# Cached pages one key per partition, rope rows ahead of pages, first scores in the last head pair

**Trace summary.** How to read it: one execution, slowest core, us unless ns; L and a number is a source line. 1 busy time by engine, 2 the same in 40 slices (tenths; PEclk the granted TensorE clock), 3 DMA queues, 4 the chain that set the end, 5 groups by cost and what they waited for, 6 DMA issues and landing times. The chain is left out here.

```text
span 1581.4 us, 32270 instructions
## 1 busy us (share of the span) xinstructions
PE 1523.6 (96%) x11757; PEld 1382.7 (87%) x11757; DVE 933.9 (59%) x1723; ACT 551.8 (35%) x1188; POOL 281.4 (18%) x508
## 2 busy tenths in 40 slices
PE   8999999999996888899999999999999999999998
PEld 8988888888885565577899999999999999999996
DVE  5676666666665666537765554455555445555547
ACT  5465665555661222232242212130221213022136
POOL 2011011110144466100011202031120203112000
PEclk9999999999997989899999999999999999999999
DMA  6112111111134888643132012020201202020003
GB/s 230 42 41 55 41 40 37 29 39 37 32 94 135 222 223 223 174 131 110 40 94 68 28 52 66 27 66 13 66 28 52 66 27 66 13 66 29 24 27 121
DMA packets 124097, 117.75 MB, mean 74 GB/s; under 512 B 38879, under 2 KB 98461, under 8 KB 123856
## 3 DMA queue, kind: packets, MB, share of 16 engines
q1 hardware_dynamic: 116256, 94.66, 20.7%
q0 software_dynamic: 7296, 20.40, 4.7%
q10 hardware_dynamic: 432, 1.21, 0.2%
HBM read 106.08 MB, written 14.34 MB: 76 GB/s over the span
## 5 line engine op out<-in xcount | busy, mean ns | idle before, releaser
L2088 PE MATMUL banks<-act_hi,up_hi 128*128 128x352 f32 (+2 forms) x1040 | 335.8, 323 | 0.7 <-PEq L1659 0.7
L2090 PE MATMUL banks<-act_hi,up_lo 128*128 128x352 f32 (+2 forms) x1040 | 335.7, 323 | 0.0
L2089 PE MATMUL banks<-act_lo,up_hi 128*128 128x352 f32 (+2 forms) x1040 | 335.4, 323 | 0.0
L2088 PEld LDWEIGHTS banks<-act_hi,up_hi 128*128 128x128 f32 x1040 | 195.6, 188 | 1.0 <-issue 0.9
L2089 PEld LDWEIGHTS banks<-act_lo,up_hi 128*128 128x128 f32 x1040 | 195.8, 188 | 0.0
L2090 PEld LDWEIGHTS banks<-act_hi,up_lo 128*128 128x128 f32 x1040 | 195.6, 188 | 0.0
L2391 DVE TENSOR_TENSOR o_t<-o_t,banks 128x352 f32<-128x352 f32 x240 | 121.0, 521 | 95.2 <-PE banks L2090 95.0
L2370 DVE SCALAR_TENSOR_TENSOR conv_out<-conv_in,conv_now,conv_out 128x1072 f32<-128x1072 f32 x42 | 64.6, 1539 | 185.4 <-ACT conv_out L2244 185.4
L1103 DVE TENSOR_REDUCE neg_max<-banks 128x1 f32<-128x896 f32 (+7 forms) x128 | 96.7, 756 | 110.4 <-PE banks L875 109.3
L2088 PE MATMUL banks<-gated_hi,down_hi 128*128 128x352 f32 x480 | 156.1, 325 | 0.0
L2089 PE MATMUL banks<-gated_lo,down_hi 128*128 128x352 f32 x480 | 154.5, 322 | 0.0
(11 more groups left out here) (342 smaller groups left out, 3130.3 us busy)
## 6 DMA issues: line engine op xcount, KB each, us to landing
weight_stage<-in_w_f_up SPq DMA_DIRECT2D x44, 512.0 KB, 4.7
page_slot<-in_cache_kv_latent SPq DMA_DIRECT2D x100, 128.0 KB, 4.1
down_stage<-in_w_f_down SPq DMA_DIRECT2D x22, 512.0 KB, 4.2
page_slot<-in_cache_kv_latent POOLq DMA_DIRECT2D x60, 128.0 KB, 4.2
rope_rows<-in_cache_k_rope SPq DMA_DIRECT2D x256, 16.0 KB, 2.0
o_blocks<-o_t POOLq DMA_DIRECT2D x32, 128.0 KB, 2.3
rope_slot<-rope_rows SPq DMA_DIRECT2D x16, 256.0 KB, 5.9
z<-in_x_prompt SPq DMA_DIRECT2D x8, 512.0 KB, 3.5
```

The costliest lines, as they stand in the source:

```text
L2088: nc.tensor.matmul(o, ws[0], xs[0], start=first, stop=False)
L2089: nc.tensor.matmul(o, ws[0], xs[1], start=False, stop=False)
L2090: return nc.tensor.matmul(o, ws[1], xs[0], start=False, stop=last)
```

**Starting point.**

| what | value |
|---|---|
| time, median of three runs | 1579.05 us (1576.88 to 1584.47) |
| the profiled execution: time, span | 1583.12 us, 1581.4 us |
| mean granted TensorE clock | 0.985 |
| TensorE matmuls, busy | 1523.6 us (96%) |
| VectorE, ScalarE, GpSimd, busy | 933.9, 551.8, 281.4 us |
| page loads (`page_slot`), 128 KB: issue to landing | 4.1 us median |
| rope row loads (`rope_slot`), 256 KB: issue to landing | 5.9 us median |

**Task.**

```python
def mla_attend_sample(q_nope, q_rope, c_kv, k_r, cache_kv_latent, cache_k_rope, page_table, w_a_uk, w_a_uv):
    past_c = cache_kv_latent[page_table].reshape(b, -1, KV_LORA)
    past_r = cache_k_rope[page_table].reshape(b, -1, QK_ROPE)
    q_lat = jnp.einsum('bqhd,chd->bqhc', q_nope, w_a_uk)
    sc_past = (jnp.einsum('bqhc,bkc->bhqk', q_lat, past_c)
               + jnp.einsum('bqhd,bkd->bhqk', q_rope, past_r)).astype(jnp.float32) * ATTN_SCALE
    sc_new = (jnp.einsum('bqhc,bkc->bhqk', q_lat, c_kv)
              + jnp.einsum('bqhd,bkd->bhqk', q_rope, k_r)).astype(jnp.float32) * ATTN_SCALE
    sc_new = jnp.where(causal, sc_new, -jnp.inf)
    p = jax.nn.softmax(jnp.concatenate([sc_past, sc_new], axis=-1), axis=-1).astype(c_kv.dtype)
    o_lat = (jnp.einsum('bhqk,bkc->bqhc', p[..., :n_past], past_c)
             + jnp.einsum('bhqk,bkc->bqhc', p[..., n_past:], c_kv))
    return jnp.einsum('bqhc,chd->bqhd', o_lat, w_a_uv)
```

**Modification.**

- Pages are laid out with one key per partition: a page's DMA writes 128 partitions of 1 KB each, where it wrote 64 partitions of 2 KB (two keys) each. The rope table follows the same order.
- The page numbers of a fill's pages on one engine are read by one call for several registers, ahead of its transfers.
- The rope rows of a step are loaded right behind the first fill of that step; before, behind the first fill of the step after it. In the prompt's last pass they go ahead of fills 3 and 4.
- Six fills instead of five are issued before the block of cached pages. Slot 5 and the second key buffer move to memory that the prompt leaves free, so that `LATE_WO` has two entries instead of three and GpSimd splits six pieces of the output weights in the block.
- The keys of the first two steps (ten transposes) are made in units 3 to 12 of the last head pair, where those of the first step were in units 10 to 14; the scores of the new tokens come in its units 12 to 15, and the cached scores of step 0 before its last values. They were the first work of the block behind it.
- The last two output stores of the prompt move from GpSimd to SyncE, and the load of the first output block to fill 10.

```diff
                 for i in range(GATHERS * p, min(GATHERS * (p + 1), DEC_BATCH * N_PAGES)):
                     f, b, j = i // 8, i % 8 // 4, i % 4
                     page = sp.value_load(m.pages[0:1, i:i + 1])
-                    sp.dma_start(m.rope_rows[f // 2, 64 * (j % 2):64 * (j % 2) + 64, f % 2, b, j // 2, :],
-                                 io["cache_k_rope"][bass.ds(page, 1)].rearrange("o (p k) c -> p (o k c)", k=2)).then_inc(gathered, 16)
+                    sp.dma_start(m.rope_rows[f // 2, :, f % 2, b, j, :],
+                                 io["cache_k_rope"][bass.ds(page, 1)].rearrange("o p c -> (o p) c")).then_inc(gathered, 16)
                 if p == 0:
                     sp.wait_ge(m.out_l[0], 32 * 5)
                     sp.wait_ge(m.out_l[1], 32 * 4)
-                    sp_pages(io, m, sp, 0)
+                    sp_pages(nc, io, m, sp, 0)
             stage_free(sp)
-            sp_pages(io, m, sp, 1)
+            sp_pages(nc, io, m, sp, 1)
             scaled(sp)
-            sp_pages(io, m, sp, 2)
+            sp_pages(nc, io, m, sp, 2)
             projected(sp)
-            sp_pages(io, m, sp, 3)
-            sp_pages(io, m, sp, 4)
             sp.wait_ge(gathered, 16 * DEC_BATCH * N_PAGES)
             rope_load(io, m, sp, 0)
+            sp_pages(nc, io, m, sp, 3)
             rope_load(io, m, sp, 1)
+            sp_pages(nc, io, m, sp, 4)
+            sp_pages(nc, io, m, sp, 5)
+            for g in (1, 0):
+                sp.wait_ge(of_ok, seq(PAIRS - 1, g) + 1)
+                o_out(sp, PAIRS - 1, g).then_inc(m.o_last, 16)
...
-            pool_pages(io, m, pool, 1)
+            pool_pages(nc, io, m, pool, 1)
             store_o(PAIRS - 2, 0)
+            scaled(pool)
+            pool_pages(nc, io, m, pool, 2)
+            projected(pool)
+            pool_pages(nc, io, m, pool, 3)
             pool.wait_ge(zr, 1)
             pool.wait_ge(qh_ok, PAIRS * len(Q_UNITS))
             for b in range(2):
...
-            projected(pool)
             queries(nc, m, 0)
-            store_o(PAIRS - 1, 3)
-            scaled(pool)
-            pool_pages(io, m, pool, 2)
-            pool_pages(io, m, pool, 3)
-            store_o(PAIRS - 1, 2)
-            pool_pages(io, m, pool, 4)
-            store_o(PAIRS - 1, 1)
-            store_o(PAIRS - 1, 0)
+            for g in (3, 2):
+                store_o(PAIRS - 1, g)
...
+                    if n in NEW_AT and p + 1 == PAIRS:
+                        if n == min(NEW_AT):
+                            pe.wait_ge(m.sr_ok, 1)
+                            pe.wait_ge(pj_act, act_count(PAIRS - 1, "ql"))
+                        new_scores(nc, m, NEW_AT[n])
                 if p + 1 < PAIRS:
                     project_unit(p + 1, NEXT_AT[NU])
                 transposes(p, NU - 1)
                 if p + 1 < PAIRS:
                     scores(p + 1, 0)
+                else:
+                    cached_scores(nc, m, pe, 0)
...
                     if not more and n in FIRST_KEYS_AT:
-                        keys_t(nc, dve, m, 0, FIRST_KEYS_AT[n])
+                        keys_t(nc, dve, m, *FIRST_KEYS_AT[n])
...
-LATE_WO = (5, 6, 7)
+LATE_WO = (6, 7)
 KEY_ROWS = (KV_LORA + ROPE) // 32
 GATHERS = 37
 BY_SP = [(0, 0), (0, 1), (0, 2), (0, 3), (1, 0)]
 BY_POOL = [(1, 1), (1, 2), (1, 3)]
-FIRST_KEYS_AT = {10: (0, 0), 11: (0, 1), 12: (1, 0), 13: (1, 1), 14: "rope"}
 KEY_PARTS = [(0, 0), (0, 1), (1, 0), (1, 1), "rope"]
-
-
-def page_load(io, m, eng, f, some, landed):
-
-    for b, j in some:
-        at = f * 8 + b * 4 + j
-        page = eng.value_load(m.pages[0:1, at:at + 1])
-        rows_, c = slice(64 * (j % 2), 64 * (j % 2) + 64), (b * 2 + j // 2) * 2 * KV_LORA
-        eng.dma_start(m.slot[f % SLOTS][rows_, c:c + 2 * KV_LORA], io["cache_kv_latent"][bass.ds(page, 1)]
-                      .rearrange("o (p k) c -> p (o k c)", k=2)).then_inc(landed, 16)
+NEW_BANK = 3
+NEW_AT = {12: 0, 13: 1, 14: 2, 15: 3}
+FIRST_KEYS_AT = {3 + i: (i // 5, KEY_PARTS[i % 5]) for i in range(10)}
+
+
+def page_load(nc, io, m, eng, f, some, landed):
+
+    at = f * 8 + some[0][0] * 4 + some[0][1]
+    pages = nc.values_load_multi_w_load_instructions(m.pages[0:1, at:at + len(some)], [eng.engine])[1]
+    for (b, j), page in zip(some, pages):
+        c = (b * 4 + j) * KV_LORA
+        eng.dma_start(m.slot[f % SLOTS][:, c:c + KV_LORA], io["cache_kv_latent"][bass.ds(page, 1)]
+                      .rearrange("o p c -> (o p) c")).then_inc(landed, 16)
...
+def score_half(n):
+
+    return slice(256 * (n % 2), 256 * (n % 2) + 256)
+
+
+def new_scores(nc, m, q):
+
+    out = m.ps[:, NEW_BANK, 256 + q * N_SAMPLE:256 + (q + 1) * N_SAMPLE]
+    for k in range(KC):
+        nc.tensor.matmul(out, m.qlt[:, k, 2 * q:2 * q + 2, :].rearrange("p b c -> p (b c)"), m.cknew[:, k, :], start=k == 0, stop=False)
+    nc.tensor.matmul(out, m.sr[0:2 * ROPE, q, :, :].rearrange("p b c -> p (b c)"), m.rtnew[:, :], start=False, stop=True).then_inc(m.new_ps, 1)
+
+
+def cached_scores(nc, m, pe, n):
+
+    q = n // STEPS
+    pe.wait_ge(m.qj_ok, q + 1)
+    pe.wait_ge(m.x_ok, 5 * (n + 1))
+    if n >= 2:
+        pe.wait_ge(m.d_ex, n - 1)
+    x = m.xt[n % 2].rearrange("p (j h b c) -> p j h b c", j=KEY_ROWS, h=2, b=2)
+    qj = m.qj[q % 2].rearrange("p (j b c) -> p j b c", j=KEY_ROWS, b=2)
+    for j in range(KEY_ROWS):
+        for b in range(2):
+            for i in range(4):
+                r = slice(32 * i, 32 * i + 32)
+                last = nc.tensor.matmul(m.ps[64 * b:64 * b + 64, i, score_half(n)], qj[r, j, b, :], x[r, j, :, b, :],
+                                        start=j == 0, stop=j == KEY_ROWS - 1)
+    last.then_inc(m.d_sc, 1)
...
-            for i in range(2):
-                sp.wait_ge(m.o_st[i], 16 * 2 * PAIRS)
-            for f in range(5, FILLS):
-                if f == 6:
-                    sp.dma_start(f32(o0[:, 1, :, :]), m.o_blocks[0]).then_inc(o0_in, 16)
+            rope_load(io, m, sp, 2)
+            for f in range(6, FILLS):
                 if f >= SLOTS:
                     sp.wait_ge(pv, f - SLOTS + 1)
-                sp_pages(io, m, sp, f)
-                if f % 2 == 0 and f >= 6:
-                    n = f // 2 - 1
+                sp_pages(nc, io, m, sp, f)
+                if f % 2 == 0:
+                    n = f // 2
                     sp.wait_ge(x_ok, 5 * (n - 1))
                     rope_load(io, m, sp, n)
-            sp.wait_ge(x_ok, 5 * (ITEMS - 2))
-            rope_load(io, m, sp, ITEMS - 1)
+                if f == 10:
+                    for i in range(2):
+                        sp.wait_ge(m.o_st[i], 16 * (2 * PAIRS - 1))
+                    sp.wait_ge(m.o_last, WD_IN + 32)
+                    sp.dma_start(f32(o0[:, 1, :, :]), m.o_blocks[0]).then_inc(o0_in, 16)
...
-            queries(nc, m, 1)
             k = 0
-            for f in range(5, FILLS):
+            for f in range(4, FILLS):
                 if f >= SLOTS:
                     pool.wait_ge(pv, f - SLOTS + 1)
-                pool_pages(io, m, pool, f)
+                pool_pages(nc, io, m, pool, f)
...
-                if f in (15, 23):
+                if f in (7, 15, 23):
                     q = (f + 1) // 8
-                    pool.wait_ge(sc, STEPS * (q - 1))
-                    pool.wait_ge(wo_lo, k)
+                    if q > 1:
+                        pool.wait_ge(sc, STEPS * (q - 1))
+                        pool.wait_ge(wo_lo, k)
                     queries(nc, m, q)
 
...
-            new_scores()
-            scores(0)
             for n in range(ITEMS):
                 if n:
                     values(n - 1)
...
                         latent_out(n // STEPS - 1)
                 transposes(n)
                 if n + 1 < ITEMS:
-                    scores(n + 1)
-            out_first(0, 3)
+                    cached_scores(nc, m, pe, n + 1)
+            out_first(0, 4)
             values(ITEMS - 1)
-            out_first(3, 6)
+            out_first(4, 7)
             latent_out(DPAIRS - 1)
-            out_first(6, 8)
+            out_first(7, 10)
...
-                    if n >= 2:
-                        dve.wait_ge(sc, n - 1)
+                    dve.wait_ge(sc, n - 1)
                     for part in some:
                         keys_t(nc, dve, m, n, part)
 
             new_max()
-            keys_ahead(1, KEY_PARTS[0:2])
             for n in range(ITEMS):
                 row_max(n)
-                if n == 0:
-                    keys_ahead(1, KEY_PARTS[2:5])
                 keys_ahead(n + 2, KEY_PARTS[0:2])
...
-        m.rope_rows = nc.dram_tensor("rope_rows", (ITEMS, P, 2, 2, 2, 2 * ROPE), F32).ap()
+        m.rope_rows = nc.dram_tensor("rope_rows", (ITEMS, P, 2, 2, 4, ROPE), F32).ap()
...
+            late_slots.append(under("page_slot5", 8 * KV_LORA))
...
-            m.xt = [m.flat[:, 4 * P:4 * P + KEY_ROWS * 512]]
+            m.xt = [m.flat[:, 4 * P:4 * P + KEY_ROWS * 512], under("keys_t1", KEY_ROWS * 512)]
```

(68 more changed lines are left out.)

**Predicted.** The prediction took VectorE's rope-row waits in the cached-page stage, on the path to the end, as the bound; 1579 - 27 (steps) - 7 (hand-over) = 1545 us, put at 1547 us, range 1528 to 1568 us.

**Outcome.** Change in run time: -1.6%.

The kernel after takes 1555.08 us (median of four runs, 1549.88 to 1558.38) against 1579.47 us for the kernel before in the same session. The ratio is 0.9839 with a 95% interval of 0.9801 to 0.9877: about 25 us, or 1.6%, faster. The profiled execution's span went from 1581.4 to 1552.0 us; these two executions lie 29.4 us apart, 5 us more than the medians.

What follows compares the result with a forecast made beforehand.

Steps and rivals of the forecast that it cites:

- the earlier rope loads on which the forecast rested: Cached-page steps: rope loads issued ahead of the following step's pages recover 60 to 70% of 41.7 us excess, about 27 us.
- the stage and the path: Cached-page stage, 491.73 to 681.07 us: later stages start when TensorE leaves it, so savings come off the end.
- the cause of the excess per step: Cached-page steps: 2.8 us excess each, 41.7 us in all, nearly all from VectorE's 44.8 us of rope-row waits.
- the layout as a risk only: Page transfers: 1 KB packets over 128 partitions might take back part of the gain; expected not to lower the rate.
- The rival by which the kernel would have been slower: Page fills: 121 ns a packet whatever its size makes 26 fills take 202 us against 173, some 1605 us; slower's chance 0.04.
- 27 us inside the steps: Fifteen cached-page steps: 60 to 70% of the 41.7 us excess saved, as pages still collide with rope loads and output weights.
- 7 us at the hand-over: Gap of 16.1 us before the first probability transpose: scores and five key transposes leave it; net saving about 7 us.
- estimated with 5 us: Last head pair: the work moved there from the hand-over costs TensorE an estimated 5 us.

**Why the forecast held in its place and direction, and where its reasoning failed.**

The forecast was 1547 us in a range of 1528 to 1568 us; 1555.1 us was measured, a gain of 24.4 us in the medians where 32 us had been forecast. That the time lies in the range is in part luck. With the layout alone taken out, and the earlier rope loads on which the forecast rested kept, the kernel took 1571.6 us, or some 1568 us by its ratio of 0.9929 to the kernel before: the upper end of the range. What brought the time well inside it is a part to which the forecast had given no gain.

**The main cause.** The change is faster mainly because a page's transfer now writes 128 partitions instead of 64. Put into the kernel before alone, this layout brought 17.6 us (ratio 0.9889, interval 0.9852 to 0.9927) and shortened a step of the cached pages from 11.55 to 10.45 us. Taken out of the kernel after, with all else kept, the time went from 1555.1 to 1571.6 us (ratio 0.9929 to the kernel before, interval 0.9908 to 0.9950, against 0.9801 to 0.9877 with it), and a step from 10.33 back to 11.57 us, its length before (11.55). With 1 KB packets on 64 partitions the kernel took 1571.5 us, so the packet's size is not the reason. Over their busy share, the transfers of the stage moved 262 GB/s before and 315 GB/s with the layout as the only change; in the kernel after they moved 315 GB/s, and with 64 partitions put back 254 GB/s in packets of 2 KB and 241 in packets of 1 KB. The Trainium skill's page "SBUF — State Buffer", section "Door 1: The DMA port swizzle", says that partitions 0 to 63 reach only half of the 16 ports through which transfers write, and gives 196 GB/s for 64 partitions and 328 for 128 in transfers of 1 MiB. The runs here agree in direction; their ratio is smaller, 1.20 to 1.31. It is that of all transfers of the stage, with several in flight and the 64-partition pages going in turn to partitions 0 to 63 and 64 to 127. No run here shows the ports themselves.

**What held: the stage and the path.** The forecast said that time saved between the hand-over from the prompt's attention to the cached pages and their sixteenth, last probability transpose comes off the end. That transpose starts 30.5 us earlier and the span of the profiled execution is 29.4 us shorter.

**What failed: the cause of the excess per step.** The forecast read VectorE's 44.8 us of waits for rope rows as the reason why a step took 11.55 us instead of 8.8, and the earlier rope loads as the cure. With the loads early but the old layout, the rope waits were gone and 45.0 us of waits for pages stood in their place, with steps of 11.57 us. With the new layout and the loads late again the kernel took 1558.6 us, 3.5 us more than after, not separable from it. And with the new layout as the only change 31.0 us of rope waits stayed, though a step had fallen to 10.45 us. What set the pace was the rate of the transfers as a whole; the rope load, issued behind a fill of the next step, was where the wait showed. The wait named the transfer that came last, and that load's place was not the cause.

**What failed: the layout as a risk only.** The forecast noted that the up-projection's 512-byte packets moved at 295 GB/s while busy and concluded that smaller packets would not lower the rate. That held, but the layout's gain stood in the sum at nothing, and it was the largest part. The comparison with the cached pages' stage, 262 GB/s while busy, was not made; it would have pointed at a gain. The rival by which the kernel would have been slower, 121 ns a packet whatever its size, is refuted: in the kernel after a packet takes 70 ns on the mean.

**Sizes.** The forecast counted 27 us inside the steps and 7 us at the hand-over. The profile has 18.2 and 12.2 us, so the first term was too large by 9 us and came from the layout. The moved work lengthened the last head pair by 4.5 us (TensorE's last instruction there started at 489.56 instead of 485.05), as estimated with 5 us. What the earlier start is worth at the end differs with the case. With the first scores moved back into the block, the first transpose came 8.1 us later than in the kernel after and the sixteenth only 3.1 us later. With the old layout put back, the first came 9.3 us earlier than in the kernel before and the sixteenth still 9.1 us earlier.

**Where the rest of the excess stands.** A step still takes 10.33 us against 8.7 us for one without a stall. VectorE's waits for transfers that are left in this stage are for pages, 28.9 us. One of them, read from the timelines of the kernel after, first GpSimd and then VectorE:

```profile
519.01 1.71 POOL L1224 DMA_DIRECT2D rope_query_tab<-in_cache_kv_latent  x3 [0.81 <-issue]
524.90 1.04 POOL L1409 CAST wo_halves<-o_t 128x1024 fp32r<-128x1024 f32 x1 [4.18 <-DMA o_t<-in_w_a_out]
526.02 2.36 POOL L1411 TENSOR_TENSOR wo_halves<-o_t,wo_halves 128x1024 fp32r<-128x1024 f32 x1
528.34 3.37 POOL L1224 DMA_DIRECT2D page_slot<-in_cache_kv_latent  x6
```

```profile
533.97 1.25 DVE L1272 STREAM_TRANSPOSE keys_t<-page_slot 128x1024 f32<-128x1024 f32 x1 [3.78 <-DMA page_slot<-in_cache_kv_latent]
```

GpSimd waits 4.18 us for a piece of the output weights and splits it, and only then issues its three pages of the next fill (the row merges them with three of the fill behind it); VectorE waits 3.78 us for the second sequence's half of that fill. This is a reading of one stall; no run took GpSimd's other work away, so it stays open how much of the excess it makes. The other parts of the change are not settled one by one either. Beyond the 17.6 us of the layout alone some 8 of the 25 us are left; with the layout taken out the rest still brought 0.71%, about 11 us, with steps as long as before (11.57 us) and a first transpose 9.3 us earlier, so it came at the hand-over. Single register loads cost nothing (1555.6 us), late rope loads and late first scores a few us each that can't be told from zero, and the sixth early fill, the earlier key transposes and the moved stores were not tried by themselves.

**What to carry to other kernels.**

Write transfers into on-chip memory over all 128 partitions before looking for gains in their order: here 64 partitions cost nearly a quarter of the rate while busy at the same packet size (241 GB/s against 315). Before a wait for one transfer is taken as a cause, compute bytes per second over the busy share of the engines and compare it with that of other transfers in the same trace; where the rate of the transfers sets the pace, moving one load ahead can move the wait to the next, as here from 44.8 us for rope rows to 45.0 us for pages. Work put in front of a stage that waits for data can be worth less at the end than at the start: 8.1 us at the first transpose were 3.1 us at the last in one case here, and 9.3 us were 9.1 us in another, so read both ends.

**What was not expected of the hardware.**

- With the new kernel's order and short issues but the old layout, a page took 6.0 to 7.2 us to land (medians by issuing engine), in the kernel before 4.1 to 4.2 us, at equal step times (11.57 and 11.55 us). A longer time to landing did not mean a slower stage. That it is time in a queue, which pages issued closer together lengthen, is a reading and not shown apart from the other changes.
- Doubling the packets of a page (1 KB instead of 2 KB, both on 64 partitions) changed the step by only 0.1 us (11.67 and 11.57), and the rate while busy fell only from 254 to 241 GB/s.
